# Gain rows spread by TensorE, states stored from ScalarE, weights issued beside x, last h moved, in an eight-core encoder step

### What does this kernel compute?

```python
def rms_norm(x, g):
    y = xf * lax.rsqrt(jnp.mean(xf * xf, axis=-1, keepdims=True) + NORM_EPS)
    return (y * g.astype(jnp.float32)).astype(x.dtype)

def block(x, s0, i):
    j = i // N_MIXERS
    h = swiglu_ffn(rms_norm(x, norm_pre[i, 0]), ffn_w_gate[i, 0], ffn_w_up[i, 0], ffn_w_down[i, 0])
    x = x + 0.5 * rms_norm(h, norm_post[i, 0])
    hn = rms_norm(x, norm_pre[i, 1])
    if i % N_MIXERS == 0:
        h, st = gla_mixer(hn, s0, ...)
    else:
        h, st = sgu_mixer(hn, ...)
    x = x + rms_norm(h, norm_post[i, 1])
    h = swiglu_ffn(rms_norm(x, norm_pre[i, 2]), ffn_w_gate[i, 1], ffn_w_up[i, 1], ffn_w_down[i, 1])
    x = x + 0.5 * rms_norm(h, norm_post[i, 2])
    return x, st
```

### Which lines change?

Four parts. (1) The gain rows of blocks 2 and 3 are no longer loaded: TensorE spreads them from the table of rows (four more rows in it), and ScalarE copies them out, that of the GLA result into a buffer of its own in the middle of the GLA stage. Only the two loads for block 1 stay. (2) The states are stored from ScalarE's queue, two heads to a transfer, instead of four transfers from GpSimd; the wait for the stores stands at the first write of the shared memory. (3) SyncE no longer waits for x before it issues the weights. (4) In the last FFN, the last chunk's h is made one weight block earlier, ahead of the splits of the last two chunks.

```diff
@@ -228,7 +228,7 @@
         _, wlo_f, wlo_e = shared(("under_wlo", [P, 2 * D], F32), (f"wlo{RING + 1}", [P, CHUNK], F32R), (f"wlo{RING}", [P, CHUNK], F32R))
         q_rows, k_own_rows, k_dec, v_rows = shared(
             ("q_rows", [P, BANK], F32), ("k_own_rows", [P, BANK], F32), ("k_dec", [P, 2, BANK], F32), ("v_rows", [P, 2, D], F32))
-        _, o_rows = shared(("under_o_rows", [P, BANK], F32), ("o_rows", [P, D], F32))
+        attention_gain, o_rows = shared(("attention_gain", [P, D], F32), ("o_rows", [P, D], F32))
         v, um = shared(("v", [P, HALF], F32), ("um", [P, HALF // P, P], F32R))
         sb("stage", [P, 2 * HALF])
         first_states, o_hi_buf, last_states, o_lo_buf = shared(
@@ -303,7 +303,7 @@
 
         OWN_TURN_AFTER = {("gate", 1, 1): 0, ("gate", FC - 1, 1): FC - 2, ("down", FC - 3, 0): FC - 1}
         OWN_TURN_AFTER.update({("down", c, 1): c + 1 for c in range(FC - 3)})
-        OWN_H_AT = {("up", 1, 0): 0, ("up", FC - 1, 0): FC - 2, ("down", FC - 2, 0): FC - 1}
+        OWN_H_AT = {("up", 1, 0): 0, ("up", FC - 1, 0): FC - 2, ("down", FC - 3, 1): FC - 1}
         OWN_H_AT.update({("gate", c + 2, 0): c + 1 for c in range(FC - 3)})
 
         def product_before(m):
@@ -350,8 +350,8 @@
 
         SMALL = 6
         LN_GAIN_BANK, LN_BIAS_BANK = banks[0], banks[1]
-        FIRST_SPREAD = 4
-        GAIN_BANKS = (banks[2], banks[3])
+        FIRST_SPREAD = 2
+        GAIN_BANKS, GAIN_BANKS_GLA = (banks[2], banks[3]), (banks[6], banks[7])
         SPATIAL_ROW = 3 * VB + 2 * (LAST - FIRST_SPREAD + 1)
         SPLIT_ROWS_AT = len(order_of["ffn"]) // 4
         K_BANKS, GATE2_BANKS, Z_BANK = (banks[4], banks[5]), (banks[4], banks[5]), banks[7]
@@ -367,7 +367,6 @@
                 sp.dma_start(x[:, 1 - t, :], a["x"][t]).then_inc(x_in[t], 16)
             sp.dma_start(ident, a["consts"][:, IDENT, :]).then_inc(const_in, 16)
             sp.dma_start(g_pre[:, :, :], a["gain_pre"]).then_inc(g_pre_in, 16)
-            sp.wait_ge(x_in[1], 16)
             for n in range(COUNT):
                 if before_in_slot[n] is not None:
                     sp.wait_ge(w_used, before_in_slot[n] + 1)
@@ -435,6 +434,7 @@
                     k4 = slice(4 * h, 4 * h + 4)
                     columns = z[:, t, :].rearrange("p (k c) -> p k c", c=P)[:, k4, :]
                     if PLAN[b][3] == OWN_ROWS:
+                        act.wait_ge(s_stored, 32)
                         op = act.activation(xhi[:, 0, k4, 0:OWN], columns[:, :, OWN:P], ACT.Copy)
                     if PLAN[b][0] != "ffn" or PLAN[b][3] != OWN_ROWS:
                         op = act.activation(xhi[:, t, k4, :], columns, ACT.Copy)
@@ -481,7 +481,7 @@
                     square_x(b, 1)
                     split(chunk0[b] + 1)
                     x_columns(b, 1)
-                if b + 1 >= FIRST_SPREAD:
+                if b > 1:
                     act.wait_ge(x_lo, 2 * pre_at(b, 1))
                     for h in range(2):
                         act.wait_ge(g_row_mm, 2 * (b + 1 - FIRST_SPREAD) + h + 1)
@@ -612,6 +612,9 @@
                 r_part_out(0)
                 ahead(11, 12)
                 r_part_out(1)
+                for h in range(2):
+                    act.wait_ge(g_row_mm, h + 1)
+                    act.activation(attention_gain[:, half(h)], GAIN_BANKS_GLA[h][:, :], ACT.Copy).then_inc(g_spread, 1)
                 ahead(13, 13)
                 for h in range(HEADS):
                     act.wait_ge(o_mm, h // 2 * 2 + 2)
@@ -626,9 +629,11 @@
                                        scale=g_head[:, part:part + 1]).then_inc(o_hi, 1)
                 act.wait_ge(o_sq, HEADS)
                 ahead(14, 14)
+                for i, some in enumerate((first_states, last_states)):
+                    act.wait_ge(upd_done, 2 * STREAMS * (i + 1))
+                    act.dma_start(outs["state"][:, 2 * i:2 * i + 2], some[:, :, :, :]).then_inc(s_stored, 16)
 
             def sgu(b):
-                act.wait_ge(s_stored, 16 * HEADS)
                 for m, (what, c, i) in enumerate(order_of["sgu"]):
                     if chunk0[b] + m + AHEAD <= chunk0[b + 1]:
                         split(chunk0[b] + m + AHEAD)
@@ -699,7 +704,8 @@
                     if h == 1:
                         dve.tensor_scalar(mean_y[:, t:t + 1], ss_y[:, 2 * t:2 * t + 1], ss_y[:, 2 * t + 1:2 * t + 2],
                                           (4 if PLAN[b - 1][0] == "ffn" else 1) * RMS_EPS, ALU.add, ALU.add).then_inc(mean_done, 1)
-                    dve.tensor_tensor(z[:, t, half(h)], y_banks(b, t)[h][:, :], z[:, t, half(h)], ALU.mult).then_inc(z_done, 1)
+                    gain = attention_gain[:, half(h)] if b == 2 else z[:, t, half(h)]
+                    dve.tensor_tensor(z[:, t, half(h)], y_banks(b, t)[h][:, :], gain, ALU.mult).then_inc(z_done, 1)
 
             def new_x(b, t, h):
                 dve.wait_ge(rstd_done, stat_at(b, t, 0))
@@ -1029,26 +1035,16 @@
                 _, layer, which, _ = PLAN[b - 1]
                 return a["norm_post"][layer, which:which + 1, :]
 
-            def load_gains(b):
-
-                if PLAN[b - 1][0] == "gla":
-                    pool.wait_ge(upd_mm, HEADS)
-                else:
-                    pool.wait_ge(x_lo, 2 * pre_at(b - 1, 1))
-                for t in post_tiles(b):
-                    pool.dma_start(z[:, t, :], gain_of_result(b).to_broadcast([P, D])).then_inc(g_post_in, 16)
+            def load_first_gains():
+
+                for t in post_tiles(1):
+                    pool.dma_start(z[:, t, :], gain_of_result(1).to_broadcast([P, D])).then_inc(g_post_in, 16)
 
             def boundary(b):
                 for at, t, of_x in [s for s in STATS if s[0] == b]:
                     pool.wait_ge(mean_done, stat_at(b, t, of_x))
                     dst, src = (rstd_x, mean_x) if of_x else (rstd_y, mean_y)
                     pool.tensor_tensor(dst[:, t:t + 1], src[:, t:t + 1], minus_half[:, 0:1], ALU.pow).then_inc(rstd_done, 1)
-                if 0 < b and b + 1 < FIRST_SPREAD and PLAN[b][0] != "gla":
-                    load_gains(b + 1)
-
-            def store_state(h):
-                pool.wait_ge(upd_done, STREAMS * (h + 1))
-                pool.dma_start(outs["state"][:, h], states[h]).then_inc(s_stored, 16)
 
             pool.memset(minus_half[:, :], -0.5).then_inc(half_set, 1)
             pool.wait_ge(half_set, 1)
@@ -1061,7 +1057,7 @@
             pool.wait_ge(x_lo, 2 * pre_at(0, 1))
             pool.dma_start(row_table_raw[:, :], a["row_table"]).then_inc(small_in, 16)
             pool.wait_ge(rows_lo, 1)
-            load_gains(1)
+            load_first_gains()
             for b, (kind, _, _, _) in enumerate(PLAN):
                 if b > 0:
                     boundary(b)
@@ -1089,9 +1085,6 @@
                         pair = slice(2 * i, 2 * i + 2)
                         pool.wait_ge(o_mean, i + 1)
                         pool.tensor_tensor(rstd_o[:, pair], mean_o[:, pair], minus_half[:, pair], ALU.pow).then_inc(o_rstd, 1)
-                    load_gains(b + 1)
-                    for h in range(HEADS):
-                        store_state(h)
                 if kind == "sgu":
                     pool.wait_ge(ln_eps, 1)
                     pool.tensor_tensor(ln_rstd[:, :], ln_var[:, :], minus_half[:, 0:1], ALU.pow).then_inc(ln_pow, 1)
@@ -1422,6 +1415,12 @@
                     mm = pe.matmul(SCORES_BANK[:, h * P:(h + 1) * P], k_cols[:, h, :], q_cols[:, h, :], start=True, stop=True)
                 mm.then_inc(scores_mm, 1)
                 rows("r", 1, (1,), {1: R_BANKS[1]})
+                pe.wait_ge(rows_hi, 2)
+                pe.wait_ge(rows_lo, 1)
+                pe.wait_ge(scores_out, HEADS)
+                pe.wait_ge(kt_out, 1)
+                for h in range(2):
+                    row_to_all(GAIN_BANKS_GLA[h][:, :], gain_row(2, h), True).then_inc(g_row_mm, 1)
                 for h in range(HEADS):
                     out = O_BANKS[h][:, h % 2 * DV:(h % 2 + 1) * DV]
                     of_v = slice(h * DV, (h + 1) * DV)
@@ -1448,6 +1447,7 @@
                 state_update(2)
                 state_update(3)
                 turn_o(1)
+                pe.wait_ge(g_spread, 2)
                 for i in range(4):
                     n = chunk(("out", i, 0))
                     for k2 in range(2):
@@ -1632,7 +1632,7 @@
         return np.ascontiguousarray(g.reshape(-1, P).T)
 
     common = {n: np.ascontiguousarray(w[n]) for n in ("norm_post", "gla_w_gate2", "gla_b_gate")}
-    rows = [w["sgu_ln_g"], w["sgu_ln_b"], w["sgu_b_in"][:, half_sgu:], w["norm_post"][1]]
+    rows = [w["sgu_ln_g"], w["sgu_ln_b"], w["sgu_b_in"][:, half_sgu:], w["norm_post"].reshape(-1, d)[1:]]
     rows = np.concatenate([r.reshape(-1, BANK) for r in rows])
     gain_pre = np.stack([columns(w["norm_pre"][layer, which]) for _, layer, which, _ in PLAN], axis=1)
```

### What did one profiled run look like?

The page is one execution under the profiler, slowest core; times in us unless marked ns, Lnnn a source line. Parts: engine busy times, 40 slices in busy tenths (PEclk is TensorE's granted clock), DMA queues, the critical chain, the costliest instruction groups (busy, mean ns, idle before and its releaser), DMA issues. The chain is left out here.

```text
span 936.2 us, 11302 instructions; the slowest of 8 cores (924.8 to 936.2 us)
## 1 busy us (share of the span) xinstructions
PE 875.1 (93%) x4586; PEld 725.5 (77%) x4586; DVE 684.2 (73%) x506; ACT 577.2 (62%) x493; POOL 28.9 (3%) x48
## 2 busy tenths in 40 slices
PE   4999999999999999799999899999789997999876
PEld 4999999999988776588888688888677775776655
DVE  4664454544457477688888798888698998999876
ACT  3644443333445675577777677777587776977663
POOL 2000000000001012100000000000000000000000
PEclk8999999999999999799999999999989999999999
DMA  7999955543454884999999999999999999999991
GB/s 203 338 330 338 296 212 191 198 180 139 180 188 169 220 275 155 280 292 337 337 337 328 340 338 339 333 335 342 333 334 335 338 329 331 339 337 337 333 338 33
DMA packets 39027, 263.74 MB, mean 282 GB/s; under 512 B 4640, under 2 KB 4912, under 8 KB 8096
## 3 DMA queue, kind: packets, MB, share of 16 engines
q1 hardware_dynamic: 37312, 257.34, 82.3%
q0 software_dynamic: 1664, 5.69, 2.4%
HBM read 261.30 MB, written 1.70 MB: 281 GB/s over the span
## 5 line engine op out<-in xcount | busy, mean ns | idle before, releaser
L691 DVE TENSOR_TENSOR wlo_sb<-raw_sb,whi_sb 128x2048 fp32r<-128x2048 f32 x242 | 548.1, 2280 | 180.8 <-ACT whi_sb L410 179.8
L410 ACT ACTIVATE whi_sb<-raw_sb 128x2048 fp32r<-128x2048 f32 x242 | 458.1, 1907 | 192.4 <-PE bank L1115 94.8
L1113 PE MATMUL bank<-whi_sb,xhi_sb 128*128 128x512 f32 x360 | 145.1, 403 | 2.1 <-DVE xlo_sb L739 2.1
L1114 PE MATMUL bank<-wlo_sb,xhi_sb 128*128 128x512 f32 x360 | 143.1, 398 | 0.0
L1115 PE MATMUL bank<-whi_sb,xlo_sb 128*128 128x512 f32 x360 | 142.8, 397 | 0.0
L1207 PE MATMUL bank<-xhi_sb,whi_sb 128*128 128x256 f32 x480 | 133.9, 279 | 0.8 <-DVE wlo_sb L691 0.8
L1209 PE MATMUL bank<-xhi_sb,wlo_sb 128*128 128x256 f32 x480 | 133.8, 279 | 0.0
L1208 PE MATMUL bank<-xlo_sb,whi_sb 128*128 128x256 f32 x480 | 133.7, 279 | 0.0
L1207 PEld LDWEIGHTS bank<-xhi_sb,whi_sb 128*128 128x128 f32 x480 | 90.0, 188 | 1.3 <-DVE wlo_sb L691 1.0
L1208 PEld LDWEIGHTS bank<-xlo_sb,whi_sb 128*128 128x128 f32 x480 | 90.0, 188 | 0.3
L1209 PEld LDWEIGHTS bank<-xhi_sb,wlo_sb 128*128 128x128 f32 x480 | 90.1, 188 | 0.0
(11 more groups left out here) (219 smaller groups left out, 937.0 us busy)
## 6 DMA issues: line engine op xcount, KB each, us to landing
raw_sb<-weights SPq DMA_DIRECT2D x241, 1024.0 KB, 22.0
raw_sb<-weights SPq DMA_DIRECT2D x12, 256.0 KB, 17.7
z_sb<-norm_post POOLq DMA_DIRECT2D x4, 512.0 KB, 14.0
x_sb<-x SPq DMA_DIRECT2D x2, 512.0 KB, 6.1
first_states_sb<-state POOLq DMA_DIRECT2D x1, 512.0 KB, 7.1
last_states_sb<-state POOLq DMA_DIRECT2D x1, 512.0 KB, 8.3
state_out<-first_states_sb POOLq DMA_DIRECT2D x2, 256.0 KB, 16.5
state_out<-last_states_sb POOLq DMA_DIRECT2D x2, 256.0 KB, 19.5
```

The lines of the kernel that those rows point to most:

```text
L410: act.activation(whi[:, n % NHI, 0:width(n)], raw[slot_of[n]][:, 0:width(n)], ACT.Copy).then_inc(w_hi, 1)
L691: dve.tensor_tensor(wlo[slot_of[n]][:, 0:width(n)], raw[slot_of[n]][:, 0:width(n)], whi[:, n % NHI, 0:width(n)].bitcast(F32), ALU.subtract ...
L1113: pe.matmul(out, hi, w[0], start=start, stop=False)
L1114: pe.matmul(out, hi, w[1], start=False, stop=False)
```

### How fast was the old version?

| what | value |
|---|---|
| median of 3 runs | 929.42 us (928.93 to 932.73) |
| profiled execution | 938.19 us, span of its slowest core 936.2 us |
| TensorE, VectorE, ScalarE busy | 93%, 73%, 62% of the span |
| DMA | 263.74 MB, mean 282 GB/s |
| granted TensorE clock, mean of a core | 0.975 to 0.982 |

### Faster or slower?

New time over old: 1.0073, so slower.

The change took 936.64 us (936.39 to 937.16, 4 runs) beside 929.17 us of the kernel before: a ratio of 1.0073, 95% interval 1.0042 to 1.0104, so slower by 0.7%. In all four runs two cores, 2 and 3, ran part of the time at a lower granted clock, and since every run of the change on that chip was so, the ratio is made of such runs.

A forecast was written before the change was run, and what follows sets the result against it. The weight stream was taken to bound the start, TensorE to be full until GLA, and transfers to bound from about 370 us. Gains of 4 + 4 + 1.5 less 0.5 made 9 us, so 920.5 us, range 914 to 927.

The forecast's parts named there:

- The rival that was named: Weights beside x delay x, boundary copies after GLA hold the splits, states slow weights: near 932 us; no chance of its own.
- Weights issued beside x: At the start: without the wait on x weights leave about 5 us earlier, third chunk near 27 us; 4 us gained.
- Gain rows: From about 370 us, DMA engines taken as full: two 512 KB broadcast loads disappear and lost rate returns; 4 us gained.
- the 3 us wait for the loaded row: At 383 us VectorE's wait for the gain vanishes, but mostly inside the full transfer stretch; counted as nothing.
- Last h: At the end: TensorE's 1.46 us wait before the last chunk goes, as it can follow piece by piece; 1.5 us gained.
- Spreads: In the GLA stage: the two spreads and copies cost about 0.5 us.

### Why was the prediction wrong?

The forecast was 920.5 us: 4 us gained at the start, 4 us by fewer transfers and 1.5 us by the last chunk's h, less 0.5 us for the spreads.

**The main cause of the measured 936.64 us is TensorE's granted clock on cores 2 and 3.** In the profiled execution it fell from 1.00 to 0.81 for the whole fourth block, about 150 us, in which TensorE started some 80 matmuls where it starts 90 at 1.00. That is worth about 150 x 10/90, or 17 us (an estimate from these counts). Those two cores ended at 934.8 and 934.0 us, while the other six ended at 913.8 to 919.0 us. The step that failed is one that the sum took without saying so or giving a reason: that the clock would stay as in the trace before. A change of the clock was in no term, no bound and no rival. The rival that was named, x and the splits held up and the time near 932 us, did not come about: the matmuls of the third weight chunk began 5 us earlier, not later.

The same program on another chip had no fall in four runs and took 921.18 us against 931.08, a ratio of 0.9895. So the chip belongs to the cause, and the program too, as the counts of falls show. On the one chip where many variants ran together the whole change fell in 6 of 6 runs and the kernel before in 3 of 14; with the wait for x put back it fell in 2 of 4, with the gain rows loaded again in 6 of 10, with the states stored by GpSimd again in 6 of 6. What sets it off is open. A return from 0.5 after the pause at the boundary is not needed for it: with the states stored by GpSimd again one core fell straight from 1.00 to 0.81 there. Nor does keeping TensorE busy through that pause prevent it: four of six such runs took 969 to 1010 us. A longer pause is no cure: with 4.5 us more of idle at each boundary one run of ten took 1018 us, on the chip where the whole change had no fall. That more dense work on more cores at once makes it likelier was tested by no run and is only a guess.

The Trainium skill (TensorE: Matmul & The Clock Gate, Part 1) describes a peak-current limiter that holds a die at 13/16 of the clock under dense matmuls on several of its cores, for as long as the load lasts. The level agrees (13/16 is 0.81) and so does the hold until the next boundary; but here two cores of a die fell and their two neighbours stayed at 1.00 in the same block, and there the measurement decides.

**Weights issued beside x: right in mechanism, the term too large.** The forecast was that the weights leave earlier when their issue no longer waits for x, and that 4 us are gained. The issue moved from 8.05 to 2.60 us and the matmuls of the third weight chunk from 31.46 to 26.51 us, on the slowest cores of the two traces. With the wait for x put back alone, the last of cores 4 to 7, which kept their clock, ended 2.7 us later than with the whole change on the same chip (921.3 against 918.6 us). So of 5 us at the start some 3 reached the end.

**Gain rows: right size by luck, wrong reason.** The step said that from 370 us on the transfers are the bound, so that fewer bytes count 4 us and the 3 us wait for the loaded row count nothing. The opposite holds at the boundary after GLA. In the trace before, TensorE was busy for all of 400 to 520 us, with 92 matmuls from 400 to 420 us at 286 GB/s and 91 in the changed kernel at 336 GB/s, and on that core ScalarE waited for no weights between 370 and 800 us. Two added pauses of 4.5 us cost 8.75 us in full, which a bound by transfers would have absorbed in part, so TensorE's order was the path there, not the bytes. Transfers did hold the work up late in the one profiled execution before, which took 938.19 us where the median is 929.42: behind 800 us ScalarE waited there 9.5 to 22.9 us in all for weights, on every core. That is no price of the loads: with the loads and the wait for x put back and the rest as changed it waited 0 to 2.9 us in all behind 370 us, and not at all on the three slowest cores. And with the rows loaded, a core that began its first product with the row 9.4 us after another, 5.9 us of them waiting for the row, ended 11.1 us after it (928.6 against 917.5 us): nothing was made up on the way. The wait of the latest core is what the spread takes away: with only the loads put back the last of cores 4 to 7 ended 4.2 us later than with the whole change on the same chip (922.8 against 918.6 us). A DMA share near 1.00 in the windows was read as the bound; where TensorE did not wait for a transfer it was none.

**Last h: agrees, not measured alone.** The step was that with h made earlier TensorE loses its 1.46 us wait at the last chunk, 1.5 us; TensorE now enters that chunk without a wait. With this part and the states on ScalarE's queue alone the kernel took 928.89 us, 2.2 us under the kernel before, and with the states stored by GpSimd again and the rest as changed the last of cores 4 to 7 ended at 918.3 us, against 918.6, so the queue showed no gain.

**Spreads: not measured alone.** The 0.5 us counted against them stands unproved; what was measured, 4.2 us, is loads against spreads.

On the chip without a fall the wait for x and the loaded rows put back cost 7.7 us (928.89 against 921.18), the other two parts 2.2 us, together 9.9 us (931.08 to 921.18). The range of 914 to 927 us held that case but not the measured one, and that its 921.18 lies so near to 920.5 is partly luck, as the 4 us of the gain rows had another reason.

### What carries over to other kernels?

A DMA share near 1.00 does not prove that transfers are the bound: look first whether an engine waited for a transfer and whether TensorE started fewer matmuls at the lower rate, then add a pause to the compute and see whether it is absorbed. In a program on several cores a load that arrives late on some of them is worth its wait on the latest core, so look at all cores before a wait is priced at nothing. When a kernel with less waiting comes out slower, read the spans and granted clocks core by core first; the busy share does not show a clock of 0.81.

### What did the runs show of the hardware?

- The granted clock had a third level beside 1.2 and 2.4 GHz (0.5 and 1.00): 0.81, held for a whole dense block until the next boundary. In the four traces with a fall in the third or fourth block (the change in two executions, the gain rows loaded again, the states stored by GpSimd again) it was cores 2 and 3 together; by their means, other pairs and whole dies fell in other runs. TensorE then started 158 to 159 matmuls in 40 us where it started 177 to 180 at 1.00.
- The fall depends on the chip: the same program fell in 6 of 6 runs on one chip and in 0 of 4 on another.
- The kernel before took 931.3, 939.9 and 931.1 us on the three chips of the experiments, so only times of one chip were set side by side for a ratio.
- A broadcast row of 512 KB that GpSimd issued at one point of the program was there in time on three cores of one execution and made VectorE wait 1.4 to 5.9 us longer on the other five.
